# FoX heads before differential heads, and bias-table matmuls moved from the input norm into attention

## The diff under test

The 16 table blocks leave the norm loop; each now writes one of the rotating banks and is followed by four VectorE copies into `BT`. FoX heads go first, and the blocks are merged into the chunk lists of the first two of them, one after every two chunks, eight a head; `bt_finish` keeps only the mask additions and follows the last block. The 64 additions that fill `fbt` become four over whole 16x16 squares. A differential head's load chunk clears the upper half of its query tile again on GpSimd, as FoX heads now fill it first.

```diff
     for t in range(2):
         for f0 in range(0, 128, 16):
             def mmb(t=t, f0=f0):
+                gbk = next_gbank()
+
                 def mm():
                     for f in range(f0, f0 + 16):
                         u0 = 255 - f - 128 * t
-                        i = PE.matmul(ps[4 + t][:, 4 * f:4 * f + 4], lhsT=cst[0:32, C_G + u0:C_G + u0 + 128],
+                        i = PE.matmul(ps[gbk][:, 4 * (f - f0):4 * (f - f0) + 4], lhsT=cst[0:32, C_G + u0:C_G + u0 + 128],
                                       rhs=rb[:, :], start=True, stop=True)
                     return i
-                T.op("pe", mm, r=["cst", "rb"], w=[bk(4 + t)])
+                T.op("pe", mm, r=["cst", "rb"], w=[bk(gbk)])
+                for h in range(4):
+                    src = ps[gbk][:, 0:64].rearrange("p (f h) -> p f h", h=4)[:, :, h]
+                    T.op("dve", lambda h=h, src=src: V.tensor_copy(out=BT[:, h, t, f0:f0 + 16], in_=src), w=[bk(gbk), ("BT", h)])
             bt_chunks.append(mmb)
 
     def bt_finish():
-        for t in range(2):
-            for h in range(4):
-                src = ps[4 + t][:].rearrange("p (f h) -> p f h", h=4)[:, :, h]
-                T.op("dve", lambda t=t, h=h, src=src: V.tensor_copy(out=BT[:, h, t, :], in_=src), w=[bk(4 + t), ("BT", h)])
         for h in range(4):
             T.op("dve", lambda h=h: V.tensor_tensor(out=BT[:, h, 0, :], in0=BT[:, h, 0, :], in1=cst[:, C_MD:C_MD + 128], op=ALU.add),
                  r=["cst"], w=[("BT", h)])
...
             T.dma("sp", xs[t % 2][:], x_d[t * 128:(t + 1) * 128, :], w=[("xs", t % 2)])
-            bt_chunks[t]()
         return f
     norm_all([(t, xs[t % 2][:], [("xs", t % 2)], pre_a(t)) for t in range(NT)], norm_mix_g_d, hT, "hT")
-    bt_finish()
...
     for h in range(4):
-        for j in range(NT):
-            T.op("dve", lambda h=h, j=j: V.tensor_scalar(out=fbt[:, h, j, j:NT], in0=cref[:, j:NT, h], scalar1=cumL[:, j, h:h + 1],
-                                                         scalar2=None, op0=ALU.add), r=["cref", "cumL"], w=[("fbt", h)])
+        T.op("dve", lambda h=h: V.tensor_tensor(out=fbt[:, h, :, :], in0=cumL[:, :, h].unsqueeze(2).broadcast_to([128, NT, NT]),
+                                                in1=cref[:, :, h].unsqueeze(1).broadcast_to([128, NT, NT]), op=ALU.add),
+             r=["cref", "cumL"], w=[("fbt", h)])
...
+            if isdiff:
+                T.op("pool", lambda: nc.gpsimd.memset(qk[slot][64:128, 0, :], 0.0), w=[("qk", slot, 0, tg) for tg in range(4)])
         chunks.append(load)
...
-    for ch in proj_chunks(0):
+    order = [4, 5, 6, 7, 0, 1, 2, 3]
+    for ch in proj_chunks(order[0]):
         ch()
-    for H in range(8):
-        attention(H, proj_chunks(H + 1) if H < 7 else [], mixT)
+    for oi, H in enumerate(order):
+        pend = proj_chunks(order[oi + 1]) if oi < 7 else []
+        if oi < 2:
+            extra = bt_chunks[8 * oi:8 * oi + 8] + ([bt_finish] if oi == 1 else [])
+            merged = []
+            while pend or extra:
+                if pend:
+                    merged.append(pend.pop(0))
+                if pend:
+                    merged.append(pend.pop(0))
+                if extra:
+                    merged.append(extra.pop(0))
+            pend = merged
+        attention(H, pend, mixT)
```

More of the change, by code:

```diff
@@ L558, in proj_chunks @@
         chunks = []
+        isdiff = H < 4
         def load():
@@ L562, in load @@
                 T.dma("pool", wq[:, :, i * 128:(i + 1) * 128], wv(w_in_d)[:, :, c0:c0 + 128], w=[("wr", slot)])
+            if isdiff:
+                T.op("pool", lambda: nc.gpsimd.memset(qk[slot][64:128, 0, :], 0.0), w=[("qk", slot, 0, tg) for tg in range(4)])
         chunks.append(load)
-        isdiff = H < 4
         dk = 64 if isdiff else 128
```

## What the kernel has to compute

```python
h = rms_norm(x, norm_mix_g)
dq, dk, dv, fq, fk, fv, f_logit = jnp.split(h @ w_in, SPLITS, axis=-1)
# 4 differential heads: two softmax maps each (dk = 64), a bias by relative position
rel = pos[None, :q1] - pos[q0:q1, None]
bias = jnp.transpose(rel_bias[t5_bucket(rel)], (2, 0, 1))
mask = chunk[None, :q1] <= chunk[q0:q1, None]
logits = jnp.where(mask, q @ k.T * scale + bias, NEG_INF)
attn = probs[:, :, 0] - lam * probs[:, :, 1]
# 4 forgetting (FoX) heads: one map (dh = 128), a decay by cumulative gates
log_f = jax.nn.log_sigmoid(f_logit + b_forget)
decay = cum_logf[:, :, q0:q1, None] - cum_logf[:, :, None, :q1]
logits = jnp.where(causal, fq @ fk.T * scale + decay, NEG_INF)
mixed = concat([o_diff, o_fox]); x = x + mixed @ w_out
x = x + memory_cross_attention(...); x = x + hierarchical_moe(...)
```

## The kernel as it stood

| | |
|---|---|
| median time | 3025.53 us |
| the profiled execution's own time, and its span on the slowest core | 3028.11 us, 3026.8 us |
| TensorE matmuls, busy | 2393.7 us (79%) |
| VectorE, busy | 993.4 us (33%) |
| ScalarE, busy | 907.9 us (30%) |
| granted TensorE clock, 30 to 158 us (input norm) | 1.00 of full speed |
| granted TensorE clock, 850 to 970 us (FoX) | 0.78 |
| TensorE and ScalarE busy in 850 to 970 us | 73.72 and 77.91 of 120 us |
| FoX exponentials (line 670), 480 | 170.1 us, 364 ns each |
| table matmuls (line 361) in the chain that ended last | 4% of the span |

### One profiled run, no edit

How to read it: one execution, slowest core, us unless ns; L and a number is a source line. 1 busy time by engine, 2 the same in 40 slices (tenths; PEclk the granted TensorE clock), 3 DMA queues, 4 the chain that set the end, 5 groups by cost and what they waited for, 6 DMA issues and landing times.

```text
span 3026.8 us, 32466 instructions; the slowest of 8 cores (3006.2 to 3026.8 us)
## 1 busy us (share of the span) xinstructions
PE 2393.7 (79%) x11255; PEld 1141.0 (38%) x11454; DVE 993.4 (33%) x1573; ACT 907.9 (30%) x1943; POOL 81.8 (3%) x95
## 2 busy tenths in 40 slices
PE   5934576767766665475668899999999999999999
PEld 5921232323322222132223444444444444444444
DVE  1231223222211111034224543443443443444444
ACT  1111465656566667403341311111111111111110
POOL 0001000000000000000000000000000000000000
PEclk9986888888887877587899799999999999999999
DMA  2124100101011000330011522212211222222202
GB/s 74 56 49 49 11 5 7 11 0 11 1 11 11 1 1 1 73 82 13 7 28 11 81 42 42 42 29 42 42 27 29 42 42 42 42 42 42 32 10 112
DMA packets 97168, 98.39 MB, mean 33 GB/s; under 512 B 36720, under 2 KB 81776, under 8 KB 97008
## 3 DMA queue, kind: packets, MB, share of 16 engines
q0 software_dynamic: 82288, 67.16, 15.4%
q1 hardware_dynamic: 14720, 29.14, 3.0%
HBM read 155.06 MB, written 8.39 MB: 54 GB/s over the span
## 4 chain that ended last, share of the span: by engine, by line
PE 68%; ACT 13%; issue 7%; DVE 7%; DMA 3%; SPq 0%; ACTq 0%; POOL 0%; DVEq 0%; another core or an unknown queue 0%; POOLq 0%
PE ps L964 15%; PE ps L969 15%; PE ps L991 14%; PE ps L574 5%; ACT ET L670 4%; PE ps L361 4%; PE ps L775 4%; PE ps L810 3%; PE ps L595 2%; PE ps L691 2%; ACT ET L653 2%; PE ps L692 2%; ACT rs L446 2%; DVE qk L457 1%; ACT rs L448 1%
## 5 line engine op out<-in xcount | busy, mean ns | idle before, releaser
L973 ACT ACTIVATE sq<-ps 128x512 bf16<-128x512 f32 x256 | 152.7, 597 | 1153.2 <-PE ps L964 1153.2
L974 DVE TENSOR_TENSOR mixT<-sq,ps 128x512 bf16<-128x512 bf16 x256 | 176.1, 688 | 696.0 <-PE ps L969 696.0
L995 DVE SCALAR_TENSOR_TENSOR xres<-ps,gates,xres 128x512 f32<-128x512 f32 x512 | 382.8, 751 | 64.6 <-PE ps L991 50.8
L691 PE MATMUL ps<-ET,vb 128*128 128x512 bf16 (+2 forms) x476 | 185.6, 390 | 160.2 <-ACT ET L650 72.2
L574 PE MATMUL ps<-hT,wr 128*128 128x512 bf16 x496 | 180.4, 524 | 90.9 <-DVE qk L457 63.2
L964 PE MATMUL ps<-hT,wr 128*128 128x512 bf16 x1003 | 241.5, 381 | 2.3 <-DVE rs L905 1.2
L969 PE MATMUL ps<-hT,wr 128*128 128x512 bf16 x1004 | 240.4, 379 | 1.1
L969 PE MATMUL ps<-hT,mixT 128*128 128x512 bf16 x1004 | 240.0, 379 | 1.1
L964 PE MATMUL ps<-hT,mixT 128*128 128x512 bf16 x1003 | 240.0, 379 | 1.1
L991 PE MATMUL ps<-mixT 128*128 128x512 bf16 x1005 | 224.9, 379 | 1.0
L991 PE MATMUL ps<-wr,mixT 128*128 128x512 bf16 x1002 | 224.8, 379 | 1.2
(11 more groups left out here) (154 smaller groups left out, 2203.0 us busy)
## 6 DMA issues: line engine op xcount, KB each, us to landing
xs<-x SPq DMA_DIRECT2D x16, 512.0 KB, 3.5
xres<-x SPq DMA_DIRECT2D x16, 512.0 KB, 20.5
wr<-w_exp_gate POOLq DMA_DIRECT2D x8, 1024.0 KB, 9.6
wr<-w_exp_up POOLq DMA_DIRECT2D x8, 1024.0 KB, 13.1
wr<-w_exp_down POOLq DMA_DIRECT2D x8, 1024.0 KB, 8.3
mixT<-w_exp_gate POOLq DMA_DIRECT2D x8, 1024.0 KB, 9.7
mixT<-w_exp_up POOLq DMA_DIRECT2D x8, 1024.0 KB, 13.0
mixT<-w_exp_down POOLq DMA_DIRECT2D x8, 1024.0 KB, 8.3
```

The source lines that it names most:

```text
L691: PE.matmul(ps[bA][:, c0:c0 + ncol], lhsT=vv[:, j, :], rhs=et[:, 0:ncol], start=first, stop=last)
L973: T.op("act", lambda gb=gb, k=k: A.activation(out=sil[k][:], in_=ps[gb][:], func=AF.Silu), w=[bk(gb), ("sil", k)])
L974: T.op("dve", lambda fb=fb, ub=ub, k=k: V.tensor_tensor(out=aTb[ab][:, fb, :], in0=sil[k][:], in1=ps[ub][:], op=ALU.mult), r=[("sil", k)], ...
L995: T.op("dve", lambda t=t, hf=hf, bnk=bnk: V.scalar_tensor_tensor(out=xres[:, t, hf * 512:(hf + 1) * 512], in0=ps[bnk][:], scalar=gates[:, ...
```

## Expected

TensorE's table matmuls were taken to pace the input norm, ahead of gate and memory stage and attention. From 3025 us, minus 90 plus 75 gave 3010 us, or 3005 us with a clock rise; range 2970 to 3042 us.

## Measured

The kernel now needs 0.69% less time.

The changed kernel takes 3003.94 us (median), the kernel before 3026.15 us in the same series; the ratio is 0.9931, 95% interval 0.9914 to 0.9948, so it is 0.7% faster. In this and all later comparisons, ratios leave out runs in which a die was disturbed, and so do the times given for the experiments.

The account below looks back on a forecast made before the run.

Parts of the forecast that it names:

- two large terms of opposite sign: Ahead of and in attention: together about 90 us off the path, against 75 us added by 16 table blocks in FoX heads.
- The norm: Input norm: without tables, buffer reload and normalisation set the pace; 16 tiles take about 60 us instead of 127, some 65 gone.
- the table's eviction: Gate stage after the norm: the table eviction that held the gate matmuls' bank goes, saving 3 us more.
- Four VectorE additions in place of 64: Memory norm: 64 small additions held it for 20.8 us; four larger ones should cost under 2 us, saving 19 us.
- the first head's queries: First head's query chunks: they lose one eviction each, saving 3 us.
- The order of heads: Attention: the new head order, like the extra GpSimd memsets, was to cost about nothing.
- The price of a block: FoX heads 4 and 5: each table block costs 4.7 us net, an estimate; 75 us for 16.
- The step that failed: FoX heads 4 and 5: during a 7 us block ScalarE works off at most 2.9 us of exponentials, then runs dry.
- TensorE's clock: Full through the tables in the norm before; if it rises in FoX heads 4 and 5 too, 3005 us instead of 3010.
- TensorE's wait for VectorE's eviction: FoX heads 4 and 5: TensorE waits 2.9 to 3.2 us before each projection group, and this wait remains with blocks.

## Looking back

### Why the prediction was right, and which terms were not

The forecast was 3010 us, or 3005 us if the clock rose: a small gain from two large terms of opposite sign. 3003.94 us was measured. The main cause of the outcome: moving the tables gives back in attention (57 us) and in the cross-attention behind it (9.5 us) all that it takes from the norm (67.8 us), and the 0.7% come from the other edits, above all the fewer additions. With the table matmuls put back into the norm and all else as changed, the ratio to the kernel before was 0.9924 (0.9904 to 0.9943), against 0.9931 (0.9914 to 0.9948) with the move.

- **The norm, forecast 65 us from the reload of a buffer (6.8 us for two tiles) and 3 us from the table's eviction: right.** With the tables in attention instead of the norm, attention started 67.8 us earlier (249.4 against 317.2 us, medians of the cores), and a buffer's turn took 6.8 to 7.4 us, each ended by the load of `x`. On VectorE, the stretch from the first tile's normalisation to the last one's takes 53 us instead of 112, and the way from there to the memory norm is 8 us shorter.
- **Four VectorE additions in place of 64, forecast 19 us: right; the first head's queries, forecast 3 us: nothing.** With the tables left in the norm, attention started 20.9 us earlier than before (317.2 against 338.1 us). The 64 additions had held VectorE, and the memory norm behind it, for 20.8 us; four take 2.17 us. Counted from the last tile's normalisation the memory norm starts 18.9 us earlier (26.3 against 45.2 us, medians of the cores), and from there to attention it takes 81.7 us as against 81.6 us before, so nothing was gained at the queries; the other 2 us are within what the cores' starts differ by. From start to start an addition took 325 ns with at most 16 elements a partition, and takes 540 ns with 256. The Trainium skill, "VectorE: DVE Perf Modes", section on the TRN2 errata, says that VectorE's operations on SBUF pay a fixed extra cost per instruction; these rows agree.
- **The order of heads, forecast at nothing: right.** Without tables in attention, attention took 921 to 923 us, against 917.4 us before, and all that follows it 1756 us, against 1760.2 us: 4 to 6 us more and 4 us less.
- **The price of a block, forecast 4.7 us net, 75 us for 16: right in direction, 57 us measured, and its parts were wrong.** The step that failed took a block at the 7 us that it had in the norm, less the 2.9 us in which ScalarE still has work; that leaves 4.1 us, and what makes it 4.7 us is not said. In attention a block takes 4.2 us (67.9 us for 16). Of that 30 us are hidden in time in which TensorE was idle before, and the other matmuls became 18 us slower: 56 us in the two heads.
- **TensorE's clock, taken as full through the tables before and as able to rise in these heads: wrong twice.** In the two heads that carry the blocks the granted clock fell, from 0.79 to 0.69 and 0.70. And it was not full in the norm, although the profile shows 1.00: the transposes of that stretch take 1.03 us for eight, as much as later transposes in a stretch that shows 0.50 (the rows are in the last section), while the fast form of the same matmul lasts 216 ns instead of 314.
- **TensorE's wait for VectorE's eviction ahead of each group of projection matmuls remains: right, and almost half of the price hangs on it.** Of 36.8 us in the two heads with blocks 26.6 us stayed, because a block stood between a group's matmuls and its norm, and nothing between the norm and the next group. With each block one place later in the list that wait was gone, attention lasted 951.3 instead of 978.3 us, and the kernel took 2970.7 us, 1.8% less than before.
- **The lower clock in the heads with blocks costs less than its slower matmuls suggest.** With dense 512-column matmuls of about the same length in the blocks' place the clock there was 0.86 and 0.87. Attention lasted 968.7 us, 9.6 us less, and three of the four executions were about 17 us shorter than with the small matmuls, while TensorE's other matmuls in these heads took 31 us less: the wait for VectorE grew as the matmuls shrank.
- **Not forecast at all: the cross-attention after it takes 9.5 us more** (all that follows attention took 1765.7 us, against 1756.2 us with the tables back in the norm). All of it lies ahead of the experts: from the load of `w_out` to the third load of `w_exp_gate` it takes 503.7 against 494.2 us, and from there to the end 1262 us with and without blocks in attention (medians of the cores). On all cores the granted clock of the cross-attention is 0.82 to 0.84 with blocks in attention, whether small or dense, and 0.87 without. Turning the PSUM banks back to their former places changed nothing (1765.6 us). The cause is open.

So the sum met the time partly by luck. The price in attention was put 18 us too high (75 against 57), and 9.5 us in the cross-attention and the 3 us of the queries made up most of that; what is left is about the 6 us between 3010 and 3004 us. The 3005 us come nearer still, but through a rise of the clock that was a fall.

### What to carry to other kernels

Work moved into another engine's waits is worth what those waits are where it is put: the same 16 blocks, one place later in the list, cost 27 us less, because they stood in the wait itself and not beside it. To judge such a move, undo it alone with everything else kept; here the other edits had made the whole gain, as far as an interval of 0.2% to either side can tell. A duration read in one stage is not the duration in another, so compare a neighbour instruction (here the transposes) in both stages first.

### What the runs showed of the hardware that was not expected

A granted clock of 1.00 at the start of a trace did not mean the upper level. The same table matmul, from the list of one line's instructions (minimum, median and maximum ns), in the norm before and in attention after:

```profile
L361 PE MATMUL ps<-rb,cst_sb x512: 342/349/371, 31.6 to 155.4; 32*128 32x4 f32 x171
```

```profile
L363 PE MATMUL ps<-rb,cst_sb x512: 247/248/371, 255.9 to 490.0; 32*128 32x4 f32 x171
```

The transposes of the kernel before, from the same list; those of the norm last 286 to 314 ns each:

```profile
L400 PE MATMUL ps<-identb,xn x400: 216/314/314, 45.4 to 1687.2; 128*128 128x128 bf16 x134
```

And a row of transposes in the kernel before's cross norm, from its timeline, with the window around it, granted 0.50, that is the lower level, 1.2 GHz:

```profile
1380.49 1.01 PE L400 MATMUL ps<-identb,xn 128*128 128x128 bf16 x8 [0.78 <-DVE xn L390]
```

```profile
1379.00:1387.00 8.00, 4.75 (x39) 3.53 (x37) 7.32 (x9) 3.03 (x9) 0.00 (x0) 0.50 0.00 1
```

From 31.6 to 155.4 us of the kernel before, TensorE was busy for 123.75 of 123.80 us, mostly with table matmuls, and the norm's instructions kept the durations of the lower level (349 ns against a median of 248 ns). The first clock record in the trace of that core comes only at 204 us, so that the 1.00 ahead of it stands for a missing record. In attention a block that starts at the upper level is followed by matmuls at the lower one (0.38 us before it, 0.63 us after it). In this kernel a TensorE busy with these small matmuls was thus no sign of the upper level. The Trainium skill, "TensorE: Matmul & The Clock Gate", section "What's actually happening", says that the throttled level is the default and activity releases it; the norm's durations agree with that default, the profile's 1.00 there does not, and the 124 busy us of the norm released nothing.

A second surprise is that the same code of the cross-attention settles at 0.82 to 0.84 or at 0.87 depending on what ran some 800 us earlier. Its largest group on TensorE over 100 us and a window of 134 us, first in the kernel after, then with the tables back in the norm:

```profile
L826 PE MATMUL ps<-hT,wr 128*128 128x512 bf16 x123 | 39.6, 493 | 18.5 <-DVE qk L459 18.5
1402.00:1536.00 134.00, 85.41 (x292) 31.54 (x292) 26.63 (x40) 46.18 (x84) 1.75 (x2) 0.83 0.11 15
```

```profile
L826 PE MATMUL ps<-hT,wr 128*128 128x512 bf16 x124 | 36.3, 454 | 18.9 <-DVE qk L457 18.5 <-issue 0.2
1408.00:1542.00 134.00, 84.22 (x302) 31.96 (x308) 26.92 (x40) 45.80 (x82) 1.75 (x2) 0.86 0.09 13
```

The waits are alike (18.5 us for VectorE), and the matmuls take 493 instead of 454 ns.
